# Attention of layer 1: one ScalarE operation copies the transposed weights of both heads of a pair

## The chip, the cores and the metric

One core of a Trainium2 chip runs the whole program. The metric is device time in microseconds of one execution; the figure of a kernel is the median of its runs. Five engines work from queues of their own, each in order: TensorE (PE, with its weight loads as PEld), VectorE (DVE), ScalarE (ACT), GpSimd (POOL) and SyncE (SP). They are held in step by semaphores: an instruction waits until a counter has reached a value, and another adds one to it when it has finished.

## The reference, cut to what matters

The model is a decoder trunk of two layers on 512 tokens of width 1024. Layer 0 mixes with a recurrent unit; layer 1 mixes with sparse attention of 12 heads (compressed, selected and window branch) and every layer attends with 4 heads to a memory of 256 rows. Each layer ends with an expert mixer (PEER), which is most of the time and is not touched here. What is touched is the softmax attention of layer 1:

```python
s = jnp.einsum('bgrqd,bgnd->bgrqn', qc, kc) * scale          # compressed keys
p_cmp = masked_softmax(s, cmp_end[None, :] <= t[:, None])
o_cmp = jnp.einsum('bgrqn,bgnd->bgrqd', p_cmp, vc)
...                                                          # selected and window: the same on longer rows
mix = g[..., 0:1] * o_cmp + g[..., 1:2] * o_sel + g[..., 2:3] * o_win
...
p = jax.nn.softmax(s.astype(jnp.float32), axis=-1)           # memory attention
return jnp.einsum('bhsm,bmhd->bshd', p, v)
```

So for each head: scores, softmax over the keys, times a gate, times the values, with the branches summed.

## The kernel before, in words

`attention` (L171 to L333) works through a list of 62 pairs. A pair is two heads that lie on partitions 0 to 63 and 64 to 127 of one tile, for one branch and one tile of 128 queries. `nsa_pairs` makes six groups of nine pairs: one for the compressed branch (all four query tiles in one, width 128), then for query tile 0, 1, 2, 3 the selected and the window branch, with row widths 128, 128, 256, 256, 384, 384, 512, 512 (causal: only keys up to the tile). `memory_pairs` adds eight pairs of width 256. The last pair of each group, and each fourth memory pair, completes an output, which ScalarE copies (L325, rounded high part) and VectorE subtracts from (L255, low part).

A pair goes through six steps on three engines:

- PE scores: one product per head (L220), and the causal mask added as a product (L224), into one of two buffers of PSUM, `psS`.
- DVE: the negative maximum of each row (L271; for the compressed pair L264 and L267).
- ACT: exponential of each head with its row sum (L309; compressed L303).
- DVE: reciprocal, gate, and the weights scaled in place (L283 to L293).
- PE transposes the weights in blocks of 128 columns into PSUM `psT` (L235), **one buffer of two halves**, half 0 for the first head and half 1 for the second; ACT copies it to SBUF, `probT`, one of three buffers (L320).
- PE values: the products with the values (L245), summed in `psO` over a group.

The order of every queue is written out. In loop step `s`, PE issues the scores of pair s, the transposes of pair s-2 and the values of pair s-3. ACT issues the exponentials of pair s, then the copies of pair s-2, then (step s-4) the high part of an output. DVE issues a subtraction that has come due (step s-5), the maximum of pair s, and the scaling of pair s-1. The scores of pair s wait for the exponentials of pair s-2, whose `psS` buffer they take over.

The semaphores that matter are `turned` (PE has written a half of `psT`, L237) and `stored` (ACT has copied a half, L321). PE's transposes of half h of pair u wait for `stored` of the same half of pair u-1, since the buffer is one; PE's values of pair u wait for both halves of pair u. A stage ends for all engines together: the output product that follows (`out_norm`) begins when the last subtraction is done. SyncE meanwhile loads the output weights and clears the gate matrix in DRAM.

Of the kernel before, what the change touches and what calls it, by code (L numbers as in the profile page):

```python
# [26 lines left out]
ACT = mybir.ActivationFunctionType  # L27
# [143 lines left out]
def attention(k, name, pairs, identr, up, w_out, ga, gmat):  # L171
# [6 lines left out]
    N = len(pairs)  # L178
    R = 3
    scored, maxed, expd, scaled = k.sig("at_scored"), k.sig("at_maxed"), k.sig("at_exp"), k.sig("at_scaled")  # L180
    turned, stored = k.sig("at_turned"), k.sig("at_stored")
    summed, high_done, out_done = k.sig("at_summed"), k.sig("at_ohigh"), k.sig("at_out")
# [4 lines left out]
    with ExitStack() as c:  # L187
# [24 lines left out]
        @block.tensor  # L212
        def _(pe):
            for step in range(N + 3):
                if step < N:
                    p = pairs[step]
                    if step >= 2:
                        pe.wait_ge(expd.sem, expd.done(step - 2))
                    for half, at, width, q, keys, first in p.scores:
                        last = pe.matmul(psS[:, step % 2, half, at:at + width], q, keys, start=first, stop=(p.mask is None))  # L220
                    if p.mask is not None:
                        mw = p.mask.shape[1]
                        for half in range(2):
                            last = pe.matmul(psS[:, step % 2, half, p.width - mw:p.width], identr, p.mask,  # L224
                                             start=False, stop=True)
                    last.then_inc(scored.sem, 1)
                u = step - 2
                if 0 <= u < N:
                    p = pairs[u]
                    pe.wait_ge(scaled.sem, scaled.done(u))  # L230
                    for half in range(2):
                        if u >= 1:
                            pe.wait_ge(stored.sem, stored.done(2 * (u - 1) + half))
                        for j in range(p.width // P):
                            last = pe.transpose(psT[:, half, j * P:(j + 1) * P], prob[:, u % R, half, j * P:(j + 1) * P],  # L235
                                                k.col("ident"))
                        last.then_inc(turned.sem, 1)  # L237
                u = step - 3
                if 0 <= u < N:
                    p = pairs[u]  # L240
                    pe.wait_ge(stored.sem, stored.done(2 * u + 1))
                    if opens[u] and group[u] >= 2:
                        pe.wait_ge(out_done.sem, out_done.done(group[u] - 2))
                    for half, j, toks, values, first, final in p.values:
                        last = pe.matmul(psO[half * HD:(half + 1) * HD, group[u] % 2, toks], values,  # L245
                                         probT[:, u % R, half, j * P:(j + 1) * P], start=first, stop=final)
                    last.then_inc(summed.sem, 1)

        @block.vector
        def _(dve):  # L250
            for step in range(N + 5):
                u = step - 5
                if 0 <= u < N and pairs[u].last:
                    dve.wait_ge(high_done.sem, high_done.done(group[u]))
                    dve.tensor_tensor(up.hlo[:, pairs[u].o, :], psO[:, group[u] % 2, :], up.hhi[:, pairs[u].o, :].bitcast(F32),  # L255
                                      ALU.subtract).then_inc(out_done.sem, 1)
                if step < N:
                    p = pairs[step]
                    s = psS[:, step % 2, :, 0:p.width]
                    dve.wait_ge(scored.sem, scored.done(step))  # L260
                    if small(p):
                        if step >= R:
                            dve.wait_ge(turned.sem, turned.done(2 * (step - R) + 1))
                        dve.tensor_reduce(nb[:, step % 4, :].rearrange("p (h t) -> p h t", h=2), per_block(s, p), AX.X,  # L264
                                          ALU.max, negate=True)
                        dve.drain()
                        dve.tensor_tensor(per_block(prob[:, step % R, :, 0:p.width], p), per_block(s, p),  # L267
                                          bc(nb[:, step % 4, :].rearrange("p (h t) -> p h t", h=2).unsqueeze(3),
                                             [P, 2, TT, p.block]), ALU.add).then_inc(maxed.sem, 1)
                    else:  # L270
                        dve.tensor_reduce(nb[:, step % 4, 0:2], s, AX.X, ALU.max, negate=True).then_inc(maxed.sem, 1)  # L271
                u = step - 1
                if 0 <= u < N:
                    p = pairs[u]
                    w = prob[:, u % R, :, 0:p.width]
                    dve.wait_ge(expd.sem, expd.done(u))
                    if small(p):
                        total, share = (x[:, u % 4, :].rearrange("p (h t) -> p h t", h=2) for x in (sm, rs))
                        dve.tensor_reduce(total, per_block(w, p), AX.X, ALU.add)
                        dve.drain()  # L280
                    else:
                        total, share = sm[:, u % 4, 0:2], rs[:, u % 4, 0:2]
                    dve.reciprocal(share, total)  # L283
                    dve.drain()
                    if p.gate is not None:
                        dve.tensor_tensor(share, share, p.gate, ALU.mult)
                        dve.drain()
                    if small(p):
                        dve.tensor_tensor(per_block(w, p), per_block(w, p), bc(share.unsqueeze(3), [P, 2, TT, p.block]),
                                          ALU.mult).then_inc(scaled.sem, 1)  # L290
                    else:
                        for half in range(2):
                            last = dve.tensor_scalar(w[:, half, :], w[:, half, :], rs[:, u % 4, half:half + 1], None, ALU.mult)  # L293
                        last.then_inc(scaled.sem, 1)

        @block.scalar
        def _(act):
            for step in range(N + 4):
                if step < N:
                    p = pairs[step]  # L300
                    act.wait_ge(maxed.sem, maxed.done(step))
                    if small(p):
                        act.activation(prob[:, step % R, :, 0:p.width], prob[:, step % R, :, 0:p.width],  # L303
                                       ACT.Exp).then_inc(expd.sem, 1)
                    else:
                        if step >= R:
                            act.wait_ge(turned.sem, turned.done(2 * (step - R) + 1))
                        for half in range(2):
                            last = act.activation(prob[:, step % R, half, 0:p.width], psS[:, step % 2, half, 0:p.width],  # L309
                                                  ACT.Exp, bias=nb[:, step % 4, half:half + 1],  # L310
                                                  accum_out=sm[:, step % 4, half:half + 1])
                        last.then_inc(expd.sem, 1)
                u = step - 2
                if 0 <= u < N:
                    p = pairs[u]
                    if u >= R:
                        act.wait_ge(summed.sem, summed.done(u - R))
                    for half in range(2):
                        act.wait_ge(turned.sem, turned.done(2 * u + half))
                        act.activation(probT[:, u % R, half, 0:p.width], psT[:, half, 0:p.width],  # L320
                                       ACT.Copy).then_inc(stored.sem, 1)  # L321
                u = step - 4
                if 0 <= u < N and pairs[u].last:
                    act.wait_ge(summed.sem, summed.done(u))
                    act.activation(up.hhi[:, pairs[u].o, :], psO[:, group[u] % 2, :], ACT.Copy).then_inc(high_done.sem, 1)  # L325
    for s in (scored, maxed, expd, scaled, summed):
        s.passed(N)
    for s in (turned, stored):
        s.passed(2 * N)
    high_done.passed(len(lasts))  # L330
    out_done.passed(len(lasts))
    loaded.passed(16)
# [2241 lines left out]
```

## Time and profile before

| | us |
|---|---|
| median of 3 runs (3364.08 to 3369.83) | 3368.72 |
| profiled execution, its own time | 3369.87 |
| its span, first to last instruction | 3368.1 |
| attention of layer 1, first to last (1783.5 to 1953.7) | 170.2 |

Over the whole span PE is busy 96%, DVE 60%, ACT 37%, POOL 57%. A line of a timeline gives the start, the duration, the engine, the source line, the operation and, in brackets, how long the engine had been idle and what released it; "x2" means two instructions in a row shown as one, with the duration of both together. The end of a matmul is modelled, so two stretches of PE are best compared by their starts.

### The profile page before, as it was taken

What the parts mean: (1) busy time and instruction counts of PE and PEld (TensorE: products, weight loads), DVE (VectorE), ACT (ScalarE), POOL (GpSimd) and SP (SyncE); (2) the same over time, 40 slices, a digit from 0 to 9 for tenths busy, and PEclk for the clock granted to TensorE, in tenths of its full rate; (3) what the DMA queues carried; (4) which work ended last, traced back from release to release, by engine and by line L of the source; (5) the groups of instructions that cost most, each with busy time, mean ns of one, the idle gap of its engine ahead of it and who ended that gap; (6) DMA issues with size and microseconds to landing.
All of it is one profiled execution on the core that took longest, in us unless ns stands there. A gap on an engine that the chain in (4) does not pass through costs nothing. (4 is left out here: it accounts for less than half of the span.)

```text
span 3368.1 us, 47579 instructions
## 1 busy us (share of the span) xinstructions
PE 3223.7 (96%) x14970; PEld 2608.7 (77%) x14970; DVE 2014.2 (60%) x4076; ACT 1241.6 (37%) x1861; POOL 1903.8 (57%) x1317
## 2 busy tenths in 40 slices
PE   8879999999998999999899979999999999999998
PEld 6557888888886888888666668888888887787887
DVE  4446767662222888888636646575742224888887
ACT  3434333333433333333425643333332223333333
POOL 0003888888887555554000005888888887555553
PEclk9989999999999999999998999999999999999999
DMA  5823656566667999999318114565666668999997
GB/s 188 289 88 103 141 125 141 117 147 143 145 145 191 334 353 352 352 355 339 123 31 288 63 36 126 117 148 119 135 145 144 146 143 264 346 353 338 353 345 273
DMA packets 396868, 680.88 MB, mean 202 GB/s; under 512 B 145008, under 2 KB 237168, under 8 KB 396528
## 3 DMA queue, kind: packets, MB, share of 16 engines
q1 hardware_dynamic: 216432, 519.89, 45.4%
q0 software_dynamic: 155648, 134.82, 20.3%
q10 hardware_dynamic: 24704, 25.17, 2.2%
q8 instruction: 38, 0.62, 0.1%
q14 instruction: 46, 0.38, 0.0%
HBM read 559.79 MB, written 119.93 MB: 202 GB/s over the span
## 5 line engine op out<-in xcount | busy, mean ns | idle before, releaser
L1712 POOL DMA_INDIRECT gate_matrix<-pe_misc x768 | 1286.1, 1675 | 432.8 <-issue 233.6
L404 PE MATMUL up_ps<-up_hhi,up_hi 128*128 128x512 f32 x2048 | 798.1, 390 | 0.0
L404 PE MATMUL up_ps<-up_hlo,up_hi 128*128 128x512 f32 x2048 | 796.8, 389 | 0.0
L404 PE MATMUL up_ps<-up_hhi,up_lo 128*128 128x512 f32 x2048 | 796.7, 389 | 0.0
L395 DVE TENSOR_TENSOR up_lo<-up_raw,up_hi 128x1024 fp32r<-128x1024 f32 x256 | 314.0, 1227 | 755.7 <-ACT up_hi L391 686.7
L1959 PE MATMUL ex_psy<-ex_vh,ex_ah 128*128 128x512 f32 x1536 | 603.7, 393 | 24.9 <-DVE ex_al L2333 24.5
L1959 PE MATMUL ex_psy<-ex_vl,ex_ah 128*128 128x512 f32 x1536 | 600.5, 391 | 0.0
L1959 PE MATMUL ex_psy<-ex_vh,ex_al 128*128 128x512 f32 x1536 | 600.2, 391 | 0.0
L1722 POOL DMA_INDIRECT ex_gv<-in_v,ga_at x256 | 265.3, 1036 | 344.6 <-DVE x_sb L2312 329.8
L404 PEld LDWEIGHTS up_ps<-up_hhi,up_lo 128*128 128x128 f32 x2048 | 384.5, 188 | 79.9
L404 PEld LDWEIGHTS up_ps<-up_hlo,up_hi 128*128 128x128 f32 x2048 | 384.6, 188 | 79.1
L404 PEld LDWEIGHTS up_ps<-up_hhi,up_hi 128*128 128x128 f32 x2048 | 384.6, 188 | 79.1
L412 ACT ACTIVATE up_z<-up_ps 128x512 f32<-128x512 f32 x256 | 153.3, 599 | 763.3 <-PE up_ps L404 757.5
L2322 DVE TENSOR_TENSOR ex_vl<-ro_wq,ex_vh 128x1024 fp32r<-128x1024 f32 x256 | 313.5, 1225 | 142.1 <-ACT ex_vh L2053 126.0
L1729 POOL DMA_INDIRECT ex_gz<-gelu,ga_at x256 | 344.3, 1345 | 94.7 <-issue 77.4
L1959 PEld LDWEIGHTS ex_psy<-ex_vh,ex_ah 128*128 128x128 f32 x1536 | 290.0, 189 | 95.9 <-issue 21.3
L2312 DVE SCALAR_TENSOR_TENSOR x_sb<-ex_gv,ex_gz,x_sb 128x1024 f32<-128x1024 f32 x256 | 328.9, 1285 | 46.3 <-issue 40.7
L2053 ACT ACTIVATE ex_vh<-ro_wq 128x1024 fp32r<-128x1024 f32 x256 | 271.3, 1060 | 195.0 <-DMA ro_wq<-in_v 184.6
L1959 PEld LDWEIGHTS ex_psy<-ex_vh,ex_al 128*128 128x128 f32 x1536 | 290.0, 189 | 61.2
L1959 PEld LDWEIGHTS ex_psy<-ex_vl,ex_ah 128*128 128x128 f32 x1536 | 290.2, 189 | 59.0
L2057 ACT ACTIVATE ex_ah<-pe_misc 128x384 fp32r<-128x384 f32 x256 | 134.6, 526 | 488.0 <-DVE pe_misc L2327 315.8
L1549 POOL MEMSET on_ones<- 128x128 f32 x2 | 0.4, 206 | 532.6 <-POOLq L187 336.2
(352 smaller groups left out, 3680.6 us busy)
## 6 DMA issues: line engine op xcount, KB each, us to landing
up_raw<-in_uT SPq DMA_DIRECT2D x256, 512.0 KB
ro_wq<-in_v SPq DMA_DIRECT2D x256, 512.0 KB
gelu<-up_z SPq DMA_DIRECT2D x256, 256.0 KB
pe_misc<-gelu SPq DMA_DIRECT2D x256, 192.0 KB
ex_gm<-gate_matrix SPq DMA_DIRECT2D x128, 384.0 KB
gate_matrix<-ga_at ACTq DMA_DIRECT2D x8, 3072.0 KB, 12.5
gate_matrix<-ga_at SPq DMA_DIRECT2D x8, 3072.0 KB, 23.0
ro_wq<-in_peer_wq SPq DMA_DIRECT2D x32, 512.0 KB
```

The source lines that it names most:

```text
L395: dve.tensor_tensor(self.lo[:, a, :, :], self.raw[:, a, :, :], self.hi[:, a, :, :].bitcast(F32), ALU.subtract).then_inc(self.lo_ready.sem, 1)
L404: last = pe.matmul(self.ps[:, a, :], w[:, a, dc, :], h[:, dc, :], start=(dc == 0 and m == 0), stop=(dc == DC - 1 and m == 2))
L412: act.activation(self.z[:, a, :], self.ps[:, a, :], ACT.Gelu_apprx_tanh).then_inc(self.gelued.sem, 1)
L1549: pool.memset(ones[:], 1.0).then_inc(s["ones"].sem, 1)
L1712: pool.indirect_dma_start(place, bass.IndirectOffsetOnAxis(ap=to[:, j:j + 1], axis=0), gates[:, j:j + 1], None, compute_op=ALU.add).then_i ...
L1722: pool.indirect_dma_start(v[:, j % NV, :], None, self.k.dram[f"v{self.l}"], bass.IndirectOffsetOnAxis(ap=self.at_v[:, j:j + 1], axis=0)).t ...
L1729: pool.indirect_dma_start(z[:, j:j + 1], None, zmat.rearrange("p k (t a) -> (p k t) a", a=1), bass.IndirectOffsetOnAxis(ap=self.at_z[:, j: ...
L1959: last = pe.matmul(psy[:, o, :], w[:, par, a, toks], v[:, par, a, cols], start=(first and a == 0 and m == 0), stop=(final and a == GT - 1 ...
L2053: act.activation(vh[:, par, a, :], vr[:, a, :], ACT.Copy).then_inc(v_hi.sem, 1)
L2057: act.activation(ah[:, par, a, :], zz[:, par, a, :], ACT.Copy).then_inc(s_["ah"].sem, 1)
L2312: dve.scalar_tensor_tensor(out=x[:, TD, :], in0=gv[:, b, :], scalar=gz[:, bass.ds(i * 4 + q, 1)], in1=x[:, TD, :], op0=ALU.mult, op1=ALU.a ...
L2322: dve.tensor_tensor(vl[:, par, a, :], vr[:, a, :], vh[:, par, a, :].bitcast(F32), ALU.subtract).then_inc(v_lo.sem, 1)
```

## The change

Both halves are copied by one ACTIVATE whose input and output have a second dimension of two (the halves), and `turned` and `stored` count pairs and not halves. The transposes of pair u wait for the whole copy of pair u-1 ahead of the first half, and the copy of pair u waits for all its transposes. All other waits keep their meaning with new counts.

```diff
@@ tensor
                     pe.wait_ge(scaled.sem, scaled.done(u))
+                    if u >= 1:
+                        pe.wait_ge(stored.sem, stored.done(u - 1))
                     for half in range(2):
-                        if u >= 1:
-                            pe.wait_ge(stored.sem, stored.done(2 * (u - 1) + half))
                         for j in range(p.width // P):
                             last = pe.transpose(psT[:, half, j * P:(j + 1) * P], prob[:, u % R, half, j * P:(j + 1) * P],
                                                 k.col("ident"))
-                        last.then_inc(turned.sem, 1)
+                    last.then_inc(turned.sem, 1)
...
-                    pe.wait_ge(stored.sem, stored.done(2 * u + 1))
+                    pe.wait_ge(stored.sem, stored.done(u))
@@ vector, and the exponentials of scalar
-                            dve.wait_ge(turned.sem, turned.done(2 * (step - R) + 1))
+                            dve.wait_ge(turned.sem, turned.done(step - R))
...
@@ scalar
-                    for half in range(2):
-                        act.wait_ge(turned.sem, turned.done(2 * u + half))
-                        act.activation(probT[:, u % R, half, 0:p.width], psT[:, half, 0:p.width],
-                                       ACT.Copy).then_inc(stored.sem, 1)
+                    act.wait_ge(turned.sem, turned.done(u))
+                    act.activation(probT[:, u % R, :, 0:p.width], psT[:, :, 0:p.width], ACT.Copy).then_inc(stored.sem, 1)
```

## Rows read from the trace of the kernel before

**Rows 1.** The page's first line.
```profile
span 3368.1 us, 47579 instructions
```

**Rows 2.** Busy time by stretch: the attention stage, then one head group; columns named.
```profile
core 0: us, PE busy (x) PEld busy (x) DVE busy (x) ACT busy (x) POOL busy (x), PEclk, DMA share, GB/s
1783.50:1953.70 170.20, 154.29 (x1352) 104.46 (x1352) 110.71 (x316) 107.87 (x363) 0.00 (x0) 0.97 0.51 174
1866.88:1890.85 23.97, 22.36 (x206) 15.35 (x205) 16.40 (x47) 15.51 (x54) 0.00 (x0) 1.00 0.03 11
```

**Rows 3.** Waits, 1780 to 1965 us: who waited for whom, us, times, longest.
```profile
ACT nsa_p L309 <- DVE nsa_nb L271: 52.1, 54, 2.5
...
PE nsa_pst L235 <- ACT nsa_pt L320: 12.4, 18, 1.6
...
ACT nsa_pt L320 <- PE nsa_pst L235: 1.5, 1, 1.5
```

**Rows 4.** Groups of instructions by shape, same stretch: busy us, mean ns; idle before.
```profile
L320 ACT ACTIVATE nsa_pt<-nsa_pst 128x256 f32<-128x256 f32 x40 | 13.2, 388 | 1.5 <-PE nsa_pst L235 1.5
...
L320 ACT ACTIVATE nsa_pt<-nsa_pst 128x512 f32<-128x512 f32 x24 | 12.9, 594 | 0.0
...
L320 ACT ACTIVATE nsa_pt<-nsa_pst 128x384 f32<-128x384 f32 x24 | 10.4, 493 | 0.0
...
L320 ACT ACTIVATE nsa_pt<-nsa_pst 128x128 f32<-128x128 f32 x36 | 8.0, 279 | 0.0
...
L1615 ACT ACTIVATE on_row<-on_ps 128x1024 f32<-128x1024 f32 x1 | 1.0, 1027 | 2.7 <-PE on_ps L1571 2.7
```

**Rows 5.** Timeline, one turn of the loop: start us, duration us, engine, line; idle before.
```profile
1874.53 0.44 PE L224 MATMUL nsa_pss<-n_masks 128*128 128x128 f32 x2
...
1875.01 1.23 DVE L271 TENSOR_REDUCE nsa_nb<-nsa_pss 128x2 f32<-128x1024 f32 x1 [0.52 <-PE nsa_pss L224]
...
1876.27 0.69 ACT L309 ACTIVATE nsa_p<-nsa_pss,nsa_nb 128x512 f32<-128x512 f32 x1 [1.10 <-DVE nsa_nb L271]
...
1877.61 0.87 ACT L320 ACTIVATE nsa_pt<-nsa_pst 128x384 f32<-128x384 f32 x2
...
1878.24 0.85 PE L235 MATMUL nsa_pst<-params_sb,nsa_p 128*128 128x128 f32 x6 [0.34 <-ACT nsa_pt L320]
```

**Rows 6.** Timeline: copies of widths 128, 256, 512 and the transposes after each.
```profile
1869.72 0.44 ACT L320 ACTIVATE nsa_pt<-nsa_pst 128x128 f32<-128x128 f32 x2
...
1870.14 0.63 PE L235 MATMUL nsa_pst<-params_sb,nsa_p 128*128 128x128 f32 x4 [1.20 <-ACT nsa_pt L320]
...
1871.80 0.66 ACT L320 ACTIVATE nsa_pt<-nsa_pst 128x256 f32<-128x256 f32 x2
...
1872.33 0.63 PE L235 MATMUL nsa_pst<-params_sb,nsa_p 128*128 128x128 f32 x4
...
1882.59 1.07 ACT L320 ACTIVATE nsa_pt<-nsa_pst 128x512 f32<-128x512 f32 x2
...
1883.66 1.06 PE L235 MATMUL nsa_pst<-params_sb,nsa_p 128*128 128x128 f32 x8
```

**Rows 7.** Timeline: VectorE after the ScalarE copy of a finished head output.
```profile
1867.49 0.69 DVE L255 TENSOR_TENSOR up_hlo<-nsa_pso,up_hhi 128x512 fp32r<-128x512 f32 x1 [1.04 <-ACT up_hhi L325]
...
1868.09 0.68 DVE L271 TENSOR_REDUCE nsa_nb<-nsa_pss 128x2 f32<-128x512 f32 x1
```

**Rows 8.** Timeline of the memory pairs and of the last pair.
```profile
1933.29 1.08 ACT L320 ACTIVATE nsa_pt<-nsa_pst 128x512 f32<-128x512 f32 x2
...
1934.21 0.66 PE L235 MATMUL nsa_pst<-params_sb,nsa_p 128*128 128x128 f32 x4
...
1950.18 0.66 PE L235 MATMUL nsa_pst<-params_sb,nsa_p 128*128 128x128 f32 x4 [0.95 <-DVE nsa_p L293]
...
1950.72 0.66 ACT L320 ACTIVATE nsa_pt<-nsa_pst 128x256 f32<-128x256 f32 x2 [1.53 <-PE nsa_pst L235]
```

More of the change, by code:

```diff
@@ L306, in _ @@
                         if step >= R:
-                            act.wait_ge(turned.sem, turned.done(2 * (step - R) + 1))
+                            act.wait_ge(turned.sem, turned.done(step - R))
                         for half in range(2):
@@ L325, in _ @@
                     act.activation(up.hhi[:, pairs[u].o, :], psO[:, group[u] % 2, :], ACT.Copy).then_inc(high_done.sem, 1)
-    for s in (scored, maxed, expd, scaled, summed):
+    for s in (scored, maxed, expd, scaled, turned, stored, summed):
         s.passed(N)
-    for s in (turned, stored):
-        s.passed(2 * N)
     high_done.passed(len(lasts))
```

## The prediction, before the changed kernel was run

> **What bounds the kernel now.** First the stretches [rows 2]: the stage that the change touches lasts 170.2 us of the 3368.1 us span [rows 1], and in it PE is busy 154.3, DVE 110.7, ACT 107.9. A gain or loss can only be a share of those 170 us, and everything after follows as a block, since the next stage starts when this one's last subtraction ends. The six head groups repeat: one takes 23.97 us, with PE busy 22.36 of it, so PE stands still 1.6 us a group, and ACT, busy 15.5, stands still 8.5 us.
>
> Then the waits [rows 3]. ACT waits 52.1 us, in 54 of the 62 pairs, for DVE's maximum; it is not the engine that is short. The copies L320 waited for the transposes once in 124, for 1.5 us: a copy nearly always comes long after its transposes, because it stands behind the exponentials of a later pair. On the other side PE waited 12.4 us, 18 times, for a copy. This is the edge that the change alters.
>
> Then one turn of the loop in order of time [rows 5]: mask product at 1874.53, maximum at 1875.01 (DVE had waited for PE), exponentials at 1876.27 (ACT had waited for DVE), the copy behind them at 1877.61, the next transposes at 1878.24 (PE had waited for the copy). Behind these transposes in PE's queue stand the values and then the scores two pairs on, which start the next such turn. So there is a ring, scores, maximum, exponentials, copy, transposes, values, scores, two pairs long; two such rings are interlaced, and PE's own work covers nearly their whole length. A delay of a transpose that waits for a copy goes round.
>
> One constant is needed: from the end of a copied half to the first transpose. The first half of the width 384 takes 0.493 us [rows 4]: 1877.61 + 0.49 = 1878.10, and the transposes start at 1878.24 [rows 5], so 0.14 us. With width 256, 1871.80 + 0.39 + 0.14 = 1872.33, which is the start in [rows 6]: that start too was set by the copy, though the view prints no wait there. With width 128, 1869.72 + 0.28 + 0.14 = 1870.14, again the row. PE starts on the first half of the buffer as soon as **half** of the copy is done.
>
> **The change part by part.**
>
> *The copy itself.* One operation on 2n elements replaces two on n. Single ones take 0.279, 0.388, 0.493 and 0.594 us for 128, 256, 384 and 512 [rows 4], that is about 0.105 per 128, and one of 1024 takes 1.027 [rows 4]. The merged ones should take 0.39, 0.59, 0.81 (on the line between 512 and 1024) and 1.03. The two halves together now take 0.44, 0.66, 0.87 and 1.07 to 1.08 [rows 5, 6 and 8] since they overlap. The merged copy ends 0.05 us earlier than the second half did: 62 x 0.05 = 3.1 us of ACT's time. ACT waits 52.1 us for DVE, so this is mostly more waiting. Bounds for the unseen operation, with two halves in one pattern: the line above, and at the dear end the full durations laid end to end, 0.56, 0.78, 0.99 and 1.19, which is 0.17 us more. I take the line, as the row of 1024 lies on it.
>
> *The transposes' wait.* They start after the whole copy and not after its first half. The price x, where the start is set by the copy, is merged time less first half: 0.39 - 0.28 = 0.11 for width 128, 0.59 - 0.39 = 0.20 (0.21 unrounded) for 256, 0.81 - 0.49 = 0.32 for 384; for 512 up to 0.43, but there the start at 1883.66 was later than the half needed: the whole copy would be ready at 1882.59 + 1.03 + 0.14 = 1883.76, so x is 0.10 [rows 6]. Behind the wait stand the values of the pair before and the next scores; the latter feed DVE. What went beside the second half's copy before, the first half's transposes, now comes after it.
>
> *Round one group.* I number the nine transposes of a group from the one after its hand-over, T1 to T9, with the copies ahead of them of widths 128, 128, 256, 256, 384, 384, 512, 512, 128. A copy's start is delayed as the transposes two steps before it in the ring are; a start also can't come before PE's earlier work. Taking the delay at the group's start as zero:
> - T2: its copy hangs on DVE. The maximum at 1868.09 started right behind the subtraction of 1867.49, which had waited for ACT's high part, queued behind a copy [rows 7]. That copy ends 0.05 earlier, so T2 is late by 0.11 - 0.05 = 0.06. T3 hangs on the same DVE work: 0.21 - 0.05 = 0.16.
> - T4: T2 + 0.21 = 0.27. T5: T3 + 0.32 = 0.48. T6: T4 + 0.32 = 0.59 (the second copy of each width is like the first).
> - T7: the larger of T6, by PE's order, and T5 + 0.10 = 0.58: 0.59. T8 and T9 follow copies that are early enough and keep 0.59.
>
> So **0.6 us a group**. The first group starts without the hand-over and loses nothing to it: 0.11 + 0.21 + 0.32 at the widths 128 to 384 by one ring, 0.7 at its end. The four whole groups after it: 2.4. The last group runs into the memory pairs: 0.6 up to the second copy of width 384, then in the memory pairs, whose half copy was ready at 1933.29 + 0.59 + 0.14 = 1934.02 and whose whole one will be at 1934.46, against a start of 1934.21 [rows 8], 0.25; then two transposes behind a width of 256, 0.21 each, less 0.05 through the subtraction. Of these the last pair takes over only 0.95, since its transposes wait for DVE's scaling (0.95 idle at 1950.18 [rows 8]), itself behind a subtraction that hangs on the copy before.
>
> *The copy's wait.* It costs only where ACT stood waiting for transposes, which is the last pair: the copy at 1950.72 came 0.54 after the first transpose [rows 8]. A half of width 256 is two blocks, 0.22 us (six blocks take 0.21 more than four [rows 5, 6]). It starts 0.22 later, ends 0.22 - 0.06 = 0.16 later, and nothing hides it: the stage's last values wait for it.
>
> *Signals.* One signal and one wait fewer a pair on PE and ACT ride on instructions that are there anyway: nothing, at most some tens of ns where PE is short, for which no row exists. The new counts elsewhere refer to the same events.
>
> *Sum.* 0.7 + 2.4 + 0.95 + 0.16 = **4.2 us longer**, on the profiled execution's own 3369.87 (span 3368.1). That execution is 1.15 above the median of the runs shown; on the median it gives 3368.7 + 4.2 = 3372.9, so about 3373. PE's waits for L320 should grow from 12.4 to some 16 or more us.
>
> **The rivals.**
> - *ACT's saving reaches the end.* If ACT set the pace, 62 x 0.055 = 3.4 us would come off: 3365. For it: the copy is on the ring, and it does end earlier. Against it: 54 waits of ACT for DVE [rows 3] and ACT at 15.5 of 23.97 us [rows 2]. 8%. The Trainium skill (Perfetto Trace Analysis, Optimizing Scalar/DVE Operations) puts ScalarE's overhead per instruction on PSUM at about 51 ns and says that grouping pays "if the engine is saturated"; an estimate from that page is 62 x 0.051 = 3.2 us. The row's 0.05 agrees with its figure; its condition isn't met here. The same section says that where Scalar or Vector isn't saturated but causes bubbles elsewhere, breaking instructions up may help, which is this change reversed.
> - *Hidden anyway.* PE is busy 22.4 of 23.97 us a group, and the delays could end in its 1.6 us of standing still, if PE's order rather than the copies sets the starts that show no wait. Then 3369, give or take 1.5. For it: only two printed waits a group, 1.5 us. Against it: the exact 0.14 in the row without a wait. 14%.
> - *The merged copy is dear (slower than before by more than the bound).* If two halves in one pattern cost the durations end to end, each x grows by 0.17. Going round as above, with the hand-over's saving turned into a loss of 0.12: T2 0.40, T4 0.78, T6 1.28, so 1.3 a group; five groups 6.4 and the rest 2.3: 8.7 longer, 3377. It decides from a merged copy that ends about 0.1 later than the two halves did. 12%.
> - *The clock.* PE's granted clock is 1.00 in the group [rows 2], the 2.4 GHz level, with the idle time it has; a fall is not expected and has no share of its own.
>
> **How the numbers follow.** Forecast 66% (3373; own range 3370 to 3376), the rivals 8, 14 and 12%. The range 3366 to 3378 takes in all but the edges of these. What a measurement of this kernel can tell from no change is about 0.2%, 6.7 us. Faster than that (below 3362) none of the cases gives: 4%, for what I have not seen. Slower than that (above 3375.5): the dear copy and the forecast's upper tail, 20%. Within it: 76%.
>
> **What would show it.** Right: 62 L320 of 0.39, 0.6, 0.8 and 1.03 us; transposes that start 0.14 after the whole copy's end; a group of 24.5 to 24.6 us instead of 23.97; a last copy some 0.2 us later after its transposes; the stage 174 to 175 us. Wrong: groups at 23.97 still (hidden), shorter (ACT), merged copies of 0.56 and 1.19 (dear), or a difference outside the stage.

## The result, and the profile after

| | before | changed |
|---|---|---|
| median, us (6 runs each) | 3366.82 (3361.98 to 3369.83) | 3377.77 (3372.69 to 3383.69) |
| span of the profiled execution, us | 3368.1 | 3377.0 |
| ratio, changed to before | | 1.0033 (1.0021 to 1.0044) |

A second measurement of the same kernel (12 runs against 35 of before) gave 1.0014 (1.0000 to 1.0028). The changed kernel is slower, by something from 0.1 to 0.3%. How much of the first 11 us belongs to the change is the question of the next sections; of the 8.9 us between the two spans of the table, 3.2 lie in the stage that was changed, 7.1 ahead of it, and behind it the changed kernel is 1.4 us shorter.

The changed kernel by stretches (the stage from its first score product to its last subtraction, then one head group from one subtraction's start to the next), against [rows 2]. Columns: stretch, its length, busy time and instructions of each engine, granted clock, DMA.

```profile
core 0: us, PE busy (x) PEld busy (x) DVE busy (x) ACT busy (x) POOL busy (x), PEclk, DMA share, GB/s
...
1790.67:1963.77 173.10, 154.96 (x1352) 104.36 (x1352) 110.70 (x316) 104.31 (x301) 0.00 (x0) 0.97 0.50 171
...
1875.58:1900.12 24.54, 22.59 (x207) 15.39 (x206) 16.41 (x48) 14.94 (x43) 0.00 (x0) 1.00 0.01 2
```

The same group takes 24.54 us and not 23.97, with the same instructions on PE and DVE in it; only ACT's work has shrunk, 14.9 against 15.5. ACT's time without work rose from 8.46 to 9.60 us, by what it saved and by what the group grew. PE's rose from 1.61 to 1.95; the other 0.23 us stand in PE's busy time (22.59 against 22.36), though the shapes and their mean durations are the same: matmul ends are modelled, and a start that is late can show without a gap ahead of it. The waits say who stood still for whom, against [rows 3]:

```profile
ACT nsa_p L309 <- DVE nsa_nb L271: 57.8, 55, 2.5
...
PE nsa_pst L235 <- ACT nsa_pt L319: 15.1, 24, 1.5
...
ACT nsa_pt L319 <- PE nsa_pst L235: 1.7, 2, 1.3
```

PE's waits for copies went from 12.4 us in 18 to 15.1 in 24 (a second profile of each kernel has 11.9 and 15.1). ACT's for DVE went from 52.1 to 57.8, but the unaltered kernel's second profile, whose first group ran long at the lower clock, has 55.6, so this total proves little. In one group at a granted clock of 1.00 they went from 7.6 to 8.4: the time that the single copy saves ScalarE is added to time in which it waits. The copies by shape, against [rows 4] (the shape is that of both halves together; busy us, mean ns):

```profile
L319 ACT ACTIVATE nsa_pt<-nsa_pst 128x1024 f32<-128x1024 f32 x12 | 12.2, 1014 | 0.1
...
L319 ACT ACTIVATE nsa_pt<-nsa_pst 128x512 f32<-128x512 f32 x20 | 11.9, 594 | 1.7 <-PE nsa_pst L235 1.7
...
L319 ACT ACTIVATE nsa_pt<-nsa_pst 128x768 f32<-128x768 f32 x12 | 9.7, 807 | 0.0
...
L319 ACT ACTIVATE nsa_pt<-nsa_pst 128x256 f32<-128x256 f32 x18 | 6.8, 380 | 0.0
```

0.380, 0.594, 0.807 and 1.014 us lie on the line through the single copies of before. Two halves in one pattern cost nothing extra.

A group in order of time. The third row is the hand-over (the subtraction); ahead of it and behind it stand the transposes T1 to T7 of the prediction, each but T4 and T6 with its copy ahead of it:

```profile
1874.68 0.38 ACT L319 ACTIVATE nsa_pt<-nsa_pst 128x256 f32<-128x256 f32 x1
...
1875.21 0.41 PE L235 MATMUL nsa_pst<-params_sb,nsa_p 128*128 128x128 f32 x2
...
1875.58 0.69 DVE L255 TENSOR_TENSOR up_hlo<-nsa_pso,up_hhi 128x512 fp32r<-128x512 f32 x1 [0.98 <-ACT up_hhi L323]
...
1877.82 0.38 ACT L319 ACTIVATE nsa_pt<-nsa_pst 128x256 f32<-128x256 f32 x1
...
1878.34 0.63 PE L235 MATMUL nsa_pst<-params_sb,nsa_p 128*128 128x128 f32 x4 [1.14 <-ACT nsa_pt L319]
...
1879.90 0.60 ACT L319 ACTIVATE nsa_pt<-nsa_pst 128x512 f32<-128x512 f32 x1
...
1880.64 0.63 PE L235 MATMUL nsa_pst<-params_sb,nsa_p 128*128 128x128 f32 x4
...
1883.45 0.84 PE L235 MATMUL nsa_pst<-params_sb,nsa_p 128*128 128x128 f32 x6 [0.17 <-ACT nsa_pt L319]
...
1885.92 0.81 ACT L319 ACTIVATE nsa_pt<-nsa_pst 128x768 f32<-128x768 f32 x1
...
1886.87 0.85 PE L235 MATMUL nsa_pst<-params_sb,nsa_p 128*128 128x128 f32 x6 [0.56 <-ACT nsa_pt L319]
...
1889.90 1.06 PE L235 MATMUL nsa_pst<-params_sb,nsa_p 128*128 128x128 f32 x8
...
1891.22 1.01 ACT L319 ACTIVATE nsa_pt<-nsa_pst 128x1024 f32<-128x1024 f32 x1
...
1892.39 1.06 PE L235 MATMUL nsa_pst<-params_sb,nsa_p 128*128 128x128 f32 x8
```

The transposes start 0.14 us behind the end of the **whole** copy: 1877.82 + 0.38 + 0.14 = 1878.34; 1879.90 + 0.60 + 0.14 = 1880.64; 1885.92 + 0.81 + 0.14 = 1886.87. In the last two rows 1891.22 + 1.01 + 0.14 = 1892.37, and 1892.39 is the start: with the width 512 the copy has just caught up with PE's own order, where the half of it that was needed had 0.3 us in hand in [rows 6].

### The profile page after: what moved, and what is told of

It reads as the page before. It is cut to its first block and busy times, and to the rows that moved or that the text cites. A ratio compares the mean times of both kernels' runs of the same rounds, so it can differ in the third digit from the quotient of the medians.

```text
span 3377.0 us, 47517 instructions
## 1 busy us (share of the span) xinstructions
PE 3229.4 (96%) x14970; PEld 2609.5 (77%) x14970; DVE 2014.6 (60%) x4076; ACT 1238.2 (37%) x1799; POOL 1899.8 (56%) x1317
```

## The experiments

Group lengths below are differences of the starts of two subtractions of the low part (L255 before), of which one stands in each head group. "Stage" is from the first score product to the end of the last subtraction, 169.8 us before and 173.1 changed (the expectations below count to its start, 0.7 less). A kernel's groups agree within 0.02 us with each other, but for the second of the five between the six subtractions of the head groups, which is 0.1 to 0.3 longer in most kernels, before included, and for the last, whose end falls among the memory pairs. They don't depend on the load of the DMA: in the kernel before, the first of them has 345 GB/s beside it and takes 23.97 us, the third has 4 GB/s and takes 23.96.

### The changed kernel again

No edit.

> The changed kernel once more, unaltered. In its trace the attention stage is 3.3 us longer (172.4 against 169.2 us from the first score product to the last subtraction), but transposes 0.14 us behind whole copies explain only that; 7.1 us of the 8.9 us between the two profiled spans had already appeared ahead of the stage, in code that does not differ. Theory A (the surplus ahead of the stage is scatter of single executions): the stage is again 172.4 +- 0.2, and the part ahead of it lies anywhere within some 4 us of the kernel before; the ratio comes nearer to 1.001. Theory B (the change makes code ahead of it slower too): the part ahead is again 5 to 9 us longer, and the ratio is again 1.003.

Measured: ratio 1.0014 (1.0000 to 1.0028), 5.4 us on the medians (3374.9 against 3369.6). Groups 24.54, 24.70, 24.53, 24.53 and 24.75, as in the first profile to 0.01 us. The stage took 173.7, of which the first group 36.2 (35.6 in the first profile). So the groups repeat, but the stage, 173.0 to the start of its last subtraction, is 0.6 longer than the first time and outside the 172.4 +- 0.2 that was expected; the first group makes all of that. The part ahead was 1789.3 us long, which is 5.7 more than in the one profile of before: that is what B said, while the ratio, 1.0014, is what A said. This run does not decide between them. That needed a second profile of before.

### The kernel before, again

No edit.

> The kernel before, unaltered, for a second profile of it. If the part ahead of the stage scatters from execution to execution, it lies somewhere from 1784 to 1791 us here too, where the one profile of before had 1783.6 and five others 1784.9 to 1790.7; if 1783.6 belongs to this kernel, it is that again within 1 us. The stage: groups of 23.97 and 24.22 again.

Its first score product:

```profile
1794.50 1.65 PE L220 MATMUL nsa_pss<-n_kc,n_proj 64*128 64x32 f32 x16 [3.13 <-PEq L1093]
```

The kernel before, unaltered, now reaches the stage at 1794.5 us, 3.5 us beyond the 1784 to 1791 that was expected and later than every other profile of the ten (1783.6 to 1791.5), and its span is 3377.1 us. That is theory A: the part ahead of the stage scatters by 11 us over executions of equal code, and the first profile of before was at the low end. The four profiles that were taken together, on one chip (this one, the two mixed kernels and the last run below), go from 1784.4 to 1794.5 by themselves. The groups are 23.97, 24.23, 23.96, 23.97 and 23.97. But its first group took 38.8 us and not 35.7, so a group can differ too, by the clock:

```profile
core 0: us, PE busy (x) PEld busy (x) DVE busy (x) ACT busy (x) POOL busy (x), PEclk, DMA share, GB/s
...
1794.50:1805.90 11.40, 10.95 (x61) 7.65 (x61) 4.86 (x17) 4.96 (x18) 0.00 (x0) 0.51 0.92 331
...
1805.90:1817.90 12.00, 12.00 (x62) 6.95 (x60) 6.27 (x16) 4.92 (x18) 0.00 (x0) 0.61 1.05 374
```

The stretch of 12 us, 11.4 us into the stage, ran at a granted clock of 0.61, where the first profile of this kernel had 0.99 at the same place. The first group is therefore no measure of the change unless the clocks agree.

### Only the wait

```diff
                     pe.wait_ge(scaled.sem, scaled.done(u))
+                    if u >= 1:
+                        pe.wait_ge(stored.sem, stored.done(2 * (u - 1) + 1))
                     for half in range(2):
-                        if u >= 1:
-                            pe.wait_ge(stored.sem, stored.done(2 * (u - 1) + half))
```

> Two copies as before, one per head, but the transposes wait for the second of them ahead of the first half: only the wait is changed. Lost overlap on the ring (my theory): each start set by a copy moves by the second half's end, 0.16, 0.27, 0.38 us for widths 128, 256, 384 and 0.15 for the first 512, so T6 and T7 of a group come to 0.8: a group of 24.75 to 24.8 us, against 23.97 before and 24.53 changed, and the stage 1 to 1.5 us longer than in the changed kernel, about 173.7. Rival (the merged operation itself is what costs, the wait is free): groups of 24.0, stage 169.2.

Measured (two subtractions of the low part, and PE's waits for the copies):

```profile
1875.66 0.69 DVE L255 TENSOR_TENSOR up_hlo<-nsa_pso,up_hhi 128x512 fp32r<-128x512 f32 x1 [1.04 <-ACT up_hhi L325]
1900.45 0.69 DVE L255 TENSOR_TENSOR up_hlo<-nsa_pso,up_hhi 128x512 fp32r<-128x512 f32 x1 [1.04 <-ACT up_hhi L325]
...
PE nsa_pst L235 <- ACT nsa_pt L320: 16.1, 24, 1.6
```

1900.45 - 1875.66 = 24.79 us a group; the stage 174.5 us, 1.4 and 0.9 more than in the two profiles of the changed kernel; ratio 1.0017 (1.0004 to 1.0030), which the total times can't tell from the changed kernel's 1.0014. The groups can: the lost overlap alone makes all of the loss and more, and the single copy gives a part back by ending earlier, 24.79 - 24.53 = 0.26 us a group. The rival, by which the operation itself costs, is out.

### The copy only for wide pairs, only for narrow pairs

```diff
+        def joined(p):
+            return p.width > 256          # the other kernel: p.width <= 256
...
-                            pe.wait_ge(stored.sem, stored.done(2 * (u - 1) + half))
+                            pe.wait_ge(stored.sem, stored.done(2 * (u - 1) + (1 if joined(pairs[u - 1]) else half)))
...
-                        last.then_inc(turned.sem, 1)
+                        if not joined(p):
+                            last.then_inc(turned.sem, 1)
+                    if joined(p):
+                        last.then_inc(turned.sem, 2)
...
-                    for half in range(2):
+                    if joined(p):
+                        act.wait_ge(turned.sem, turned.done(2 * u + 1))
+                        act.activation(probT[:, u % R, :, 0:p.width], psT[:, :, 0:p.width], ACT.Copy).then_inc(stored.sem, 2)
+                    for half in range(0 if joined(p) else 2):
```

> One copy for the pairs of width 384 and 512 alone; two copies and half-wise waits for 128 and 256. By the working of the ring, with its second chain: T2, T3, T4 keep their time, T5 and T6 are 0.32 late, T7 is the larger of T6 and T5 + 0.10 = 0.42, and a group takes 23.97 + 0.42 = 24.39 us. If instead each merged copy cost the same wherever it stands (0.56 over 9 = 0.06 a copy), the four of them would make it 24.2; if the prices simply added over both rings, 0.32 + 0.32 + 0.10 = 0.74, 24.7.

Measured (two subtractions, and a joined copy of width 384 with the transposes behind it):

```profile
1871.15 0.69 DVE L261 TENSOR_TENSOR up_hlo<-nsa_pso,up_hhi 128x512 fp32r<-128x512 f32 x1 [1.04 <-ACT up_hhi L334]
1895.51 0.69 DVE L261 TENSOR_TENSOR up_hlo<-nsa_pso,up_hhi 128x512 fp32r<-128x512 f32 x1 [1.04 <-ACT up_hhi L334]
...
1881.27 0.81 ACT L326 ACTIVATE nsa_pt<-nsa_pst 128x768 f32<-128x768 f32 x1
...
1882.22 0.85 PE L238 MATMUL nsa_pst<-params_sb,nsa_p 128*128 128x128 f32 x6 [0.67 <-ACT nsa_pt L326]
```

1895.51 - 1871.15 = 24.36 us. Each of these two kernels was executed once, so their total times (3375.2 and 3375.8) say nothing; the group lengths do.

> One copy for the pairs of width 128 and 256 alone; two copies for 384 and 512. By the ring: T2 0.06, T3 0.16, T4 0.27, T5 0.16, T6 and T7 0.27, so a group takes 24.24 us, and the two kernels' surpluses, 0.42 and 0.27, don't add up to the 0.56 of the changed kernel since the ring takes the larger of its chains. Same price for each copy: five copies, 0.31, 24.3 (too near to tell apart here; the wide kernel tells). If prices added over both rings: 0.06 + 0.21 + 0.21, 24.45.

Measured (two subtractions; then one slow stretch with its granted clock in the last columns):

```profile
1899.24 0.69 DVE L261 TENSOR_TENSOR up_hlo<-nsa_pso,up_hhi 128x512 fp32r<-128x512 f32 x1 [0.98 <-ACT up_hhi L334]
1923.46 0.69 DVE L261 TENSOR_TENSOR up_hlo<-nsa_pso,up_hhi 128x512 fp32r<-128x512 f32 x1 [0.98 <-ACT up_hhi L334]
...
core 0: us, PE busy (x) PEld busy (x) DVE busy (x) ACT busy (x) POOL busy (x), PEclk, DMA share, GB/s
...
1849.00:1874.80 25.80, 23.99 (x206) 16.10 (x205) 16.40 (x47) 15.24 (x48) 0.00 (x0) 0.93 0.97 321
```

1923.46 - 1899.24 = 24.22 us. The surpluses are 0.39 (wide) and 0.25 (narrow), and with all copies joined, in the changed kernel, 0.56, less than their sum of 0.64, as the ring's larger-of-two working said, and neither the same price for each copy (24.2 for the wide) nor prices added over both rings (24.7 and 24.45) comes near. The second group of this kernel took 25.76 us: in that stretch, shown last above, the granted clock was 0.93 and PE was busy 23.99 us, with the instructions the same.

### The copy ahead of the exponentials

In ScalarE's loop the block of the copies (pair s-2) is moved ahead of that of the exponentials (pair s); nothing else changes. Once on the kernel before, once on the changed one.

```diff
             for step in range(N + 4):
+                u = step - 2
+                if 0 <= u < N:
+                    ...                      # the wait for summed, the copies L319 to L321
                 if step < N:
                     p = pairs[step]
                     act.wait_ge(maxed.sem, maxed.done(step))
...
-                u = step - 2
-                if 0 <= u < N:
-                    ...
```

> The kernel before with one reordering: ScalarE issues the copies of pair s-2 ahead of the exponentials of pair s, and no longer behind them. ScalarE had been waiting there for VectorE's maximum (52 us in total), and the transposes are done by about then. Theory (ring through maximum, exponentials, copy, transposes sets 6 to 7 of 9 starts): the copy leaves the ring, PE waits for it near 0 instead of 12.4 us, a group falls from 23.97 to between 22.4 (PE's busy time) and 23.3 us, the stage by 4 to 9 us to 160 to 165. Rival (PE's own order sets the pace, or the later exponentials become the ring: a copy of 0.4 to 1.1 us ahead of them): groups of 23.9 or longer, VectorE and PE waiting for the exponentials.

Measured: ratio 0.9969 (0.9954 to 0.9984). A group by its window:

```profile
core 0: us, PE busy (x) PEld busy (x) DVE busy (x) ACT busy (x) POOL busy (x), PEclk, DMA share, GB/s
...
1893.88:1916.28 22.40, 21.85 (x210) 15.10 (x206) 16.39 (x49) 15.99 (x52) 0.00 (x0) 1.00 0.01 2
```

and ScalarE's waits, with one turn in order of time (in this kernel L306 is the copy and L318 the exponential):

```profile
ACT nsa_pt L306 <- PE nsa_pst L235: 43.3, 60, 2.6
...
ACT nsa_p L318 <- DVE nsa_nb L271: 4.6, 7, 0.8
...
1902.38 0.84 PE L235 MATMUL nsa_pst<-params_sb,nsa_p 128*128 128x128 f32 x6
...
1902.99 0.87 ACT L306 ACTIVATE nsa_pt<-nsa_pst 128x384 f32<-128x384 f32 x2 [0.66 <-PE nsa_pst L235]
...
1903.84 0.69 ACT L318 ACTIVATE nsa_p<-nsa_pss,nsa_nb 128x512 f32<-128x512 f32 x1
...
1905.07 0.84 PE L235 MATMUL nsa_pst<-params_sb,nsa_p 128*128 128x128 f32 x6
```

22.40 us a group where 23.97 stood, the low end of what was expected. ACT now waits for the transposes (43.3 us, 60 times) and hardly for the maximum, and no wait of the transposes for a copy is left in the list. The copy of 1902.99 ends at 1903.86 and the next transposes come at 1905.07, 1.2 us later: the copy is off the ring.

> The changed kernel with the same reordering of ScalarE's queue. If the change costs only because the copy lies on the ring behind the exponentials, then with the copy off the ring its price of 0.56 us a group goes: the group within 0.15 us of the split kernel with the same reordering. If it costs for another reason (the merged operation, the joined wait as such), it stays 0.4 to 0.6 us a group slower than that one. The merged copy must wait for all transposes of its pair, by which it may start 0.1 to 0.45 us later than the first half did; if exponentials become the ring, up to 0.3 us a group of that shows.

Measured: ratio 0.9975 (0.9960 to 0.9989). A group by its window (columns as in the last window):

```profile
1885.00:1907.40 22.40, 21.84 (x206) 15.10 (x206) 16.41 (x48) 15.16 (x44) 0.00 (x0) 1.00 0.01 2
```

The same 22.40 us: in a steady group the joined copy costs nothing where it isn't on the ring. It still costs 0.15 to 0.17 at each of the last three subtractions, where the memory pairs run: 22.51, 8.51 and 4.24 us with the joined copy against 22.36, 8.34 and 4.09 with the two. The last of these, 4.25 against 4.09, is there in the other order of the queue too. The ratios, 0.9975 and 0.9969, are too coarse to tell the two kernels apart.

> The kernel before with ScalarE's copies of pair s-2 ahead of the exponentials of pair s, a second time, for its gain over the kernel before. Its stage took 163.1 us against 169.9 in the first profile, of which the first group, 37.7 against 35.7, was run partly at the lower TensorE clock. If that was scatter, the stage is 159 to 163 us, the groups 22.40 again, and the ratio 0.997 +- 0.001.

Measured: ratio 0.9965 (0.9953 to 0.9977), 3359.3 against 3371.5 us; groups 22.40 and a stage of 159.6, within the 159 to 163 expected. The first group took 37.7 us in the first profile and 34.2 here: in the 12 us that begin 11.4 us into the stage the granted clock was 0.61 there and 0.97 here.

## Why the prediction was right, and where it was short

It said 3373 us, 4.2 longer than its own execution, and within 0.2% as the likeliest class. Measured were 3377.8 in the first measurement, 1.0033, and 1.0014 in the second. The 3377.8 lies outside that class and outside the forecast's own range (3370 to 3376), and inside the full range of 3366 to 3378 by 0.2 us only, which is luck: most of what brought it there is not in the working, and the base was 1.9 us too high (before's median was 3368.7 over three runs and is 3366.8 over six). It is also just what the rival of the dear copy gave, 3377; only the traces tell them apart. Step by step:

- **The ring and what bounds the stage.** Shown, by taking the copy off it: a group fell from 23.97 to 22.40, of which PE is busy 21.85. The 0.14 us from copy to transposes is the same in the changed kernel. PE's waits for the copies came to 15.1 us and not to "some 16 or more".
- **The single copy's time.** 0.38, 0.59, 0.81 and 1.01 us against 0.39, 0.59, 0.81 and 1.03 predicted. The dear copy of the rivals is out.
- **The saving of ScalarE.** It became waiting (ACT without work 8.46 us of a group before, 9.60 changed), as said; the rival in which it reaches the end is out. The Trainium skill's page (Perfetto Trace Analysis, Optimizing Scalar/DVE Operations) attaches to grouping the condition that the engine is saturated; the traces agree, with 15.5 busy of 23.97 us a group and a loss. Its other sentence, that splitting an instruction may help where an unsaturated engine causes bubbles elsewhere, is the change read backwards, with 0.56 us a group here.
- **A group.** 0.59 predicted, 0.56 or 0.57 measured, but 0.47 in the second, so the four whole groups came to 2.2 and not 2.4. The working was a chain of delays, and its links can be held against the trace. Counted from the start of the hand-over's subtraction, T2 to T7 come at 2.76, 5.06, 7.87, 11.29, 14.32 and 16.81 us in the changed kernel and at 2.65, 4.84, 7.55, 10.75, 13.67 and 16.17 before ([rows 5 to 7] and the lines below). Less the 0.05 by which the hand-over itself is earlier (its subtraction waited 0.98 us and not 1.04), they are 0.06, 0.17, 0.27, 0.49, 0.60 and 0.59 late; predicted were 0.06, 0.16, 0.27, 0.48, 0.59 and 0.59. One link is missing in it: T1 too starts 0.14 behind its copy in both kernels (1866.53 + 0.28 + 0.14 = 1866.95 and 1874.68 + 0.38 + 0.14 = 1875.20), so it pays 0.11 as well. T2 doesn't inherit that: its copy hangs on DVE's work behind the subtraction and starts 2.23 and 2.24 us after it. Before, T1, T4 and T6 with the copies of T1 and T6:

```profile
1866.53 0.44 ACT L320 ACTIVATE nsa_pt<-nsa_pst 128x128 f32<-128x128 f32 x2
...
1866.95 0.41 PE L235 MATMUL nsa_pst<-params_sb,nsa_p 128*128 128x128 f32 x2
...
1875.04 0.84 PE L235 MATMUL nsa_pst<-params_sb,nsa_p 128*128 128x128 f32 x6
...
1880.54 0.87 ACT L320 ACTIVATE nsa_pt<-nsa_pst 128x384 f32<-128x384 f32 x2
...
1881.16 1.07 PE L235 MATMUL nsa_pst<-params_sb,nsa_p 128*128 128x128 f32 x8
```

  The two mixed kernels, with 0.39 and 0.25 against 0.42 and 0.27, show that the larger-of-two rule holds and not a sum.
- **The first group.** 0.7 predicted. At nearly equal clock (0.50, then 0.99, in the first profile of before, and 0.50, then 1.00, in the second of the changed kernel) 0.6. The first profile of the changed kernel, with 0.55 and then 1.00, shows nothing of it (35.6 against 35.7).
- **The memory pairs and the tail.** The last group with the memory pairs: 24.75, 9.42 and 4.25 against 23.97, 9.28 and 4.10, together 1.1 more, as predicted (0.95 + 0.16). The last copy came 0.75 us after its first transpose and not 0.54:

```profile
1960.34 0.66 PE L235 MATMUL nsa_pst<-params_sb,nsa_p 128*128 128x128 f32 x4 [0.67 <-DVE nsa_p L293]
...
1961.09 0.60 ACT L319 ACTIVATE nsa_pt<-nsa_pst 128x512 f32<-128x512 f32 x1 [1.32 <-PE nsa_pst L235]
```

Together the stage's surplus is 3.2 us in one profile and 3.8 in the other, against 4.2; what was sized too high is the whole groups and the first one.

What the prediction was short of is the rest of the first measurement's 11 us. It had named "a difference outside the stage" as a sign of being wrong, and the first two profiles show one: 7.1 us ahead of the stage. The earliest of it, 3.1 us by 160 us, goes with the clock, before and changed:

```profile
core 0: us, PE busy (x) PEld busy (x) DVE busy (x) ACT busy (x) POOL busy (x), PEclk, DMA share, GB/s
...
133.00:160.00 27.00, 18.19 (x88) 12.64 (x88) 15.17 (x20) 8.12 (x22) 0.00 (x0) 0.88 0.71 234
```

```profile
133.00:160.00 27.00, 18.19 (x81) 12.25 (x80) 15.17 (x20) 8.31 (x22) 0.00 (x0) 0.75 0.62 205
```

0.88 against 0.75 over the same 27 us. Of the ten profiles two show 0.88, one 0.82 and seven 0.75 there, and the unaltered kernel has one of each end. The rest lies in layer 0's expert mixer: in the same two profiles the lag is 2.9 us at 1000 us and 7.1 at 1600. The unaltered kernel's second profile came 10.9 us later to the stage than its first. So these 7 us are shown not to need the change. Yet the six runs of the first measurement all lay above all six of before. Chance can do that, but seldom: if two sets of six are drawn from the second measurement's 35 runs of before, and 3.8 us are added to one, their medians lie 10.9 us or more apart in about 4% of the draws. The second measurement, with twelve runs, whose 1.0014 fits the stage alone (3.2 to 3.8 us is 1.0010 to 1.0011), says that it was mostly not the change, but its interval, up to 1.0028, doesn't exclude a part. That stays open.

## What to carry to other kernels

Before two short operations on an unsaturated engine are joined, look at who waits for the first of them: a consumer that starts on half of the data loses that overlap, and where the operation lies on a ring the loss goes round once a turn, while the saved overhead turns into waiting. The price can be worked out from starts and ends alone, as full time less first half, carried round with the larger of the two arrivals at each step. And where such a copy stands behind something that its engine is waiting for, move it ahead in the queue first: here that was worth 1.6 us a group and 0.3% of the whole.

## What the runs showed that was not expected

Executions of the same code differ ahead of the changed stage by 11 us (1783.6 to 1794.5), three times what this change costs, so one profile of each kernel cannot place a total difference of 0.3%; the stage's own stretches repeat to 0.02 us a group where the granted clock is 1.00. At the start of the stage PE runs at 0.50 to 0.55 over the first 11 us in every profile (0.50 is the 1.2 GHz level). When it rises differs, and the first group takes 35.7 us in one execution of the kernel before and 38.8 in another. A dip of the granted clock to 0.93 over one group made it 1.5 us longer than its neighbours, where the same group of other kernels is 0.1 to 0.3 longer.
